# Twenty modulation pieces of a two-layer block: from TensorE matmuls to VectorE multiply-adds

## The chip, the cores and the metric

One of the eight cores of a Trainium2 chip runs the whole program. The metric is the device time in microseconds, the median of several runs; the kernel before has 3454.66 us (three runs, 3452.32 to 3454.87).

## What is computed

Two layers of a transformer-like block over a latent stream (1024 tokens of 1024 features) and a context stream (256 tokens). Layer 0 mixes with two kinds of attention, layer 1 with a long convolution and a state-space scan. Every layer scales, shifts and gates by a modulation that depends on a conditioning vector alone:

```
cond_x = jax.nn.silu(c)[:, None, :]
cond_c = jax.nn.silu(c_ctx)
for i in range(DEPTH):
    need_ctx = i < DEPTH - 1
    mx = jnp.split(cond_x @ ada_w[i] + ada_b[i], 6, axis=-1)
    mc = jnp.split(cond_c @ ada_w[i] + ada_b[i], 6, axis=-1)
    hx = modulate(rms_norm(x, g[0]), mx[0], mx[1])
    hc = modulate(rms_norm(ctx, g[0]), mc[0], mc[1])
    ...
    x = x + mx[2] * rms_norm(ox, g[1])
    x = x + mx[5] * rms_norm(sq_relu_mlp(modulate(rms_norm(x, g[2]), mx[3], mx[4]), ff_w1[i], ff_w2[i]), g[3])
```

A modulation is a vector of 1024 times a matrix of 1024 x 6144 for each stream and layer. All arithmetic is float32; large products are split into a rounded high part and a low part and take three matmuls.

## The kernel before

The program runs in stages that end with a barrier of all engines: the opening (norm of the input, `opening`), the attention projections (`project_attention`, `project_low`, `project_up`), `attention`, `out_and_mlp` of layer 0, and layer 1. Each engine has its own program, written out by hand, and the engines meet by semaphores.

The matrix `ada_w` of a layer is cut into 12 pieces of 512 columns, two for each of the six parts (shift, scale and gate of the mixer, then of the MLP). The class `Modulation` makes a piece: SP loads 2 MB (`load`, L132), TensorE multiplies it by the conditioning in four column groups of 32 (`multiply`, L143, eight matmuls of 512 columns), ScalarE copies the result (`copy`, L153), TensorE turns it so that features lie on partitions (`turn`, L162, four matmuls of two columns), and VectorE adds the bias and folds in the norm's gain (`bias`, L173 to L181). Ten pieces of layer 0 are made in the opening, the first four before the first norm can be scaled, the other six between its steps (`AFTER`). The remaining two and all 12 of layer 1 are made in `project_attention`, one in each of 14 steps.

In the opening the tokens are three chunks (512, 512, 256). For each, ScalarE squares the eight feature tiles (L266), TensorE adds them up (L241), ScalarE takes the root by Ln and Exp (L273, L275), VectorE scales (L322), ScalarE shifts and rounds (L284), VectorE takes the rest (L327).

In `project_attention` a step is one weight tile and one chunk: 24 product matmuls (L396), the turn of the last step's piece, the multiplication of this step's piece, then the sum of squares by head of the last unit (L476) and the rotation matmul of the unit before (L483). Ln and Exp (L519, L521) and the gain product (L540) lie between those two.

`attention` runs over 176 slots of 128 keys: eight head pairs, in each two blocks of 512 queries with ten slots and one of 256 with two. In a slot TensorE makes scores (L1140 or L1137 and L1138, with L1143), ScalarE their exponents (L1238), TensorE the values (L1153), and GpSimd adds the exponents up (L1313). Five slots of exponents are kept, so an exponent waits for the add five slots back. Beside this, for a later block, TensorE makes leading scores (L1176 to L1180) into one buffer of three PSUM banks and VectorE takes their maximum (L1280); each waits for the other. At the end of a block TensorE adds up the accumulated exponents over partitions (L1199), and VectorE makes the final product (L1287). GpSimd's first add of a block waits for the sum of the block but one before.

`out_and_mlp` walks over steps of one weight tile: 24 for the output projection, 192 for the MLP (64 a chunk), 12 for the next layer's first projection. ScalarE rounds each weight tile (L1648) and VectorE splits it (L1741), two steps ahead; in an MLP step VectorE then makes the hidden product (L1828, L1831) or adds a result (L1841).

Of the kernel before, what the change touches and what calls it, by code (L numbers as in the profile page):

```python
# [23 lines left out]
P = 128  # L24
# [82 lines left out]
class Modulation:  # L107


    SLOTS = 3  # L110

    def __init__(self, nc, g, d, mem, sems, pieces, banks):
        self.g, self.w_in, self.order, self.banks = g, sems[:3], pieces, banks
        self.sel_in, self.made, self.copied, self.turned, self.biased, self.folded = sems[3:]
# [70 lines left out]
ADA_FIRST = [(0, piece) for piece in (2, 3, 0, 1, 4, 5, 6, 7, 8, 9)]  # L185
ADA_LATER = [(0, piece) for piece in (10, 11)] + [(1, piece) for piece in range(ADA_PIECES)]


def opening(nc, g, d):
# [9 lines left out]
    names += " ada_in0 ada_in1 ada_in2 sel_in made copied turned biased folded"  # L199
    with stage(nc, names) as (mem, sems):  # L200
# [4 lines left out]
        A = len(ADA_FIRST)  # L205
# [4 lines left out]
        AFTER = {6: 4, 9: 5, 12: 6, 15: 7, 18: 8, 21: 9}  # L210
        with nc.Block() as block:
            @block.sync
            def _(sp):
# [14 lines left out]
                for i in range(NEEDED, A):  # L228
                    ada.load(sp, i)
# [5 lines left out]
            def _(pe):  # L235
# [15 lines left out]
                for i in range(NEEDED, A):  # L251
                    ada.multiply(pe, i)
                    ada.turn(pe, i)
                    if i == NEEDED:
                        add_squares(2)

            @block.scalar
            def _(act):
                def of_x(c):
                    a, n = spans[c]  # L260
                    act.wait_ge(x_in[c], 16)
                    for k in range(KT):
# [14 lines left out]
                def shift(c, tiles):  # L277
# [3 lines left out]
                    for k in tiles:  # L281
# [3 lines left out]
                        if q + 1 in AFTER:  # L285
                            ada.copy(act, AFTER[q + 1])

# [8 lines left out]
                of_x(1)  # L296
                shift(0, range(0, 4))
                root(1)
                shift(0, range(4, KT))
                of_x(2)  # L300
                shift(1, range(0, 4))
                root(2)
                shift(1, range(4, KT))
# [3 lines left out]
            def _(dve):  # L307
# [7 lines left out]
                for c, (a, n) in enumerate(spans):  # L315
                    dve.wait_ge(rstd, c + 1)
                    for k in range(KT + LAG):
# [6 lines left out]
                        if k >= LAG:  # L324
# [4 lines left out]
                            if q - LAG + 1 in AFTER:  # L329
                                ada.bias(dve, AFTER[q - LAG + 1])  # L330

# [68 lines left out]
def project_attention(nc, g, d, sc):  # L400
# [11 lines left out]
    names += " ada_in0 ada_in1 ada_in2 sel_in made copied turned biased folded"  # L412
# [3 lines left out]
    with stage(nc, names) as (mem, sems):  # L416
        tabs_in, product, raw_out, squared, meaned, logged, rstd, normed, rotated, halves, roped, res_rounded, res_split = sems[4:17]
        stored = sems[17:19]
        ada = Modulation(nc, g, d, mem, sems[19:], ADA_LATER, (7,))
# [5 lines left out]
        with nc.Block() as block:  # L425
            @block.sync
            def _(sp):
                ada.load_selector(sp)
                for dst, src in ((by_head, "by_head"), (swap, "swap_a"), (cos, "cos_a"), (sin, "sin_a")):
                    sp.dma_start(dst[:], d[src]).then_inc(tabs_in, 16)  # L430
                for i in range(ada.SLOTS):
                    ada.load(sp, i)
                ada.load(sp, ada.SLOTS)
                for u, (t, a, n) in enumerate(units):
                    ada.load(sp, u + 1 + ada.SLOTS)
# [13 lines left out]
            def _(pe):  # L449
# [8 lines left out]
                for step in range(U + 2):  # L458
# [9 lines left out]
                    ada.turn(pe, step - 1)  # L468
                    ada.multiply(pe, step)
# [21 lines left out]
            def _(act):  # L491
                act.preload_act_table_set("natural_log_exp_and_others")
                ring.round_piece(act, 0)
                for step in range(U + 3):
                    ada.copy(act, step - 1)
# [28 lines left out]
            def _(dve):  # L524
                ring.split_piece(dve, 0)
                dve.wait_ge(tabs_in, 64)
                for step in range(1, U + 3):
                    ada.bias(dve, step - 1)
# [428 lines left out]
def attention(nc, g, sc, out, w_next):  # L957
# [7 lines left out]
    PAIRS, RING, LAG, WIDE, CYCLE = 8, 5, 2, 512, 22  # L965
    BLOCKS = ((0, 512, 0, KTILES), (512, 512, 0, KTILES), (1024, 256, LAT // P, KTILES))
# [56 lines left out]
    names = ("w_in w_rounded w_split late_stored lead_in0 lead_in1 rest_in0 rest_in1 ranked maxed rowed row_copied row_put0 row_put1 scored exped valued added evicted spread logged inverse finished")  # L1023
    with stage(nc, names) as (mem, sems):
        w_in, w_rounded, w_split, late_stored, sems = *sems[:4], sems[4:]
# [10 lines left out]
        flat = g.ps[:, S_BANK:S_BANK + 3, :].rearrange("p b n -> p (b n)")  # L1036
        put_by = [32 * ((u + 1) // 2) for u in range(U)]

        with nc.Block() as block:
            @block.sync  # L1040
            def _(sp):
# [61 lines left out]
                for i in range(START, N):  # L1103
                    if i in row_at:
                        put_rows(row_at[i])
# [16 lines left out]
            def _(pe):  # L1122
# [60 lines left out]
                def rows_of(u):  # L1183
# [4 lines left out]
                    if sums_before_row[u]:  # L1188
                        pe.wait_ge(logged, sums_before_row[u])
                    pe.matmul(g.ps[0:n, ROW_BANK, 0:P], neg_max[:, u % 2, 0:n], g.ident[:], start=True, stop=True).then_inc(rowed, 1)  # L1190

                def sums_of(u):
# [4 lines left out]
                    pe.wait_ge(row_copied, rows_before_sum[u])  # L1197
                    for h in range(2):
# [3 lines left out]
                for i in range(START, N + LAG + 4):  # L1202
                    if 0 <= i < N:
                        scores_of(i)
                    if i % 2 == 0:
                        continue
                    if i - 1 in rank_at:
# [4 lines left out]
                    for x in (i - 1, i):  # L1212
                        if x in row_at:
                            rows_of(row_at[x])
                    if i in rank_at:
                        leading_scores(rank_at[i])
                    for x in (i - 1, i):
                        if x - LAG - 2 in final:
                            sums_of(final.index(x - LAG - 2))

            @block.scalar
            def _(act):
# [32 lines left out]
                for i in range(START, N + LAG + 4):  # L1255
                    if 0 <= i < N:
                        exponents(i)
                    if i - 1 in row_at:
                        copy_rows(row_at[i - 1])
                    if i - LAG in final:  # L1260
# [9 lines left out]
            def _(dve):  # L1270
# [45 lines left out]
def out_and_mlp(nc, g, src, w_out, w_ff, x_from, x_mid, x_to, layer, norm_to, tokens, ring, w_next=None, next_to=None, narrow_next=None, w_after=()):  # L1316
# [16 lines left out]
    units = [(i, half) for i, (c, e, j) in enumerate(steps) for half in range(1 if e is None or (c is not None and j < HT) else 2)]  # L1333
# [1983 lines left out]
```

## Time and profile before

| | us |
|---|---|
| median of three runs | 3454.66 |
| profiled execution, its span | 3457.7 |
| TensorE matmuls busy in it | 3317.7 (96%) |
| VectorE busy | 1818.6 (53%) |
| ScalarE busy | 1291.3 (37%) |
| GpSimd busy | 691.5 (20%) |

The profile is one execution on the chip. Busy matmuls are pipelined, so the record of one overlaps the next; the distance between starts tells what one costs. In square brackets stands the idle time of an engine ahead of an instruction, and after the arrow what ended it. PEclk is the granted TensorE clock as a share of its upper level.

### The profile page before, as it was taken

The numbers are of one execution on the slowest core, as the hardware profiler recorded it, in microseconds if no ns is written. First come the engines' busy times: TensorE is split into PE (matmuls) and PEld (weight loads), VectorE is DVE, ScalarE is ACT, GpSimd is POOL, SyncE is SP. The second block draws the span as 40 slices with busy tenths as digits, with TensorE's granted clock in tenths as the row PEclk, the third lists the DMA queues.
The fourth block names the chain that finished last, engine by engine and source line by source line (L and its number), as shares of the span: only waits on it lengthen the run. The fifth ranks groups of instructions, "written<-read, shape, count | busy, mean of one in ns | idle before, by whom it ended". The sixth has DMA issues, their size and how long they took to land. (4 is left out here: it accounts for less than half of the span.)

```text
span 3457.7 us, 39533 instructions
## 1 busy us (share of the span) xinstructions
PE 3317.7 (96%) x15472; PEld 2443.2 (71%) x15472; DVE 1818.6 (53%) x2304; ACT 1291.3 (37%) x2118; POOL 691.5 (20%) x383
## 2 busy tenths in 40 slices
PE   6999999999999999999999999898999999999998
PEld 3666444555788888888889878652456788888886
DVE  3233544433555544554586444588576654445444
ACT  4333344445553333333454223452113532233332
POOL 0000478667331101300120100110011320002001
PEclk8999999999999999999999999999999999999999
DMA  8753533321253333433465311102513333333333
GB/s 329 290 214 103 179 65 77 77 61 48 98 171 127 112 97 97 146 98 96 131 195 175 113 62 39 51 1 101 203 49 109 132 126 97 98 98 117 121 98 104
DMA packets 134552, 406.62 MB, mean 118 GB/s; under 512 B 24153, under 2 KB 38265, under 8 KB 130016
## 3 DMA queue, kind: packets, MB, share of 16 engines
q1 hardware_dynamic: 134368, 404.11, 36.1%
q8 instruction: 123, 2.02, 0.2%
q14 instruction: 61, 0.50, 0.0%
HBM read 345.05 MB, written 58.92 MB: 117 GB/s over the span
## 5 line engine op out<-in xcount | busy, mean ns | idle before, releaser
L1598 PE MATMUL psum<-hid_high,w_high_and_low 128*128 128x512 f32 (+1 forms) x1536 | 416.3, 356 | 11.7 <-DVE hid_low L1831 9.4
L1581 PE MATMUL psum<-h_high,w_high_and_low 128*128 128x512 f32 (+1 forms) x1536 | 415.6, 356 | 0.7 <-DVE w_high_and_low L1741 0.7
L1648 ACT ACTIVATE w_high_and_low<-w_raw 128x1024 fp32r<-128x1024 f32 x226 | 238.6, 1056 | 342.3 <-PE psum L1598 238.8
L1853 POOL TENSOR_TENSOR squares_then_rstd_of_out<-squares_then_rstd_of_out,square_out 128x512 f32<-128x512 f32 (+1 forms) x69 | 103.2, 1495 | 1277.1 <-ACT square_out L1663 1277.1
L1741 DVE TENSOR_TENSOR w_high_and_low<-w_raw,w_high_and_low 128x1024 fp32r<-128x1024 f32 x226 | 285.7, 1265 | 90.9 <-ACT w_high_and_low L1648 90.2
L1313 POOL TENSOR_TENSOR probs_added<-probs_added,probs_turned 128x1024 f32<-128x1024 f32 x128 | 308.1, 2407 | 66.6 <-ACT probs_turned L1238 54.0
L1598 PEld LDWEIGHTS psum<-hid_high,w_high_and_low 128*128 128x128 f32 x1536 | 274.2, 190 | 54.5 <-DVE hid_low L1831 7.8
L1581 PEld LDWEIGHTS psum<-h_high,w_high_and_low 128*128 128x128 f32 x1536 | 273.1, 189 | 42.5 <-DVE w_high_and_low L1741 1.3
L1280 DVE TENSOR_REDUCE row_max<-psum 128x1 f32<-128x1280 f32 x120 | 179.0, 1492 | 228.5 <-PE psum L1176 137.2
L1828 DVE TENSOR_TENSOR hid_high<-hid_relu_and_square 128x512 fp32r<-128x512 f32 (+1 forms) x160 | 111.5, 697 | 351.3 <-ACT hid_relu_and_square L1731 351.2
L1598 PE MATMUL psum<-hid_low,w_high_and_low 128*128 128x512 f32 (+1 forms) x768 | 272.2, 354 | 0.0
L1581 PE MATMUL psum<-h_low,w_high_and_low 128*128 128x512 f32 (+1 forms) x768 | 271.7, 354 | 0.0
L1238 ACT ACTIVATE probs_turned<-psum 128x512 f32<-128x512 f32 (+1 forms) x352 | 189.3, 577 | 198.1 <-PE psum L1143 183.9
L1731 ACT ACTIVATE hid_relu_and_square<-psum 128x512 f32<-128x512 f32 (+1 forms) x160 | 88.5, 553 | 409.9 <-PE psum L1581 409.8
L1581 PE MATMUL psum<-h_high,first_w_high_and_low 128*128 128x512 f32 x688 | 218.1, 391 | 0.0
L1598 PE MATMUL psum<-hid_high,first_w_high_and_low 128*128 128x512 f32 x672 | 211.8, 390 | 0.0
L1153 PE MATMUL psum<-probs_turned,v_pair 128*64 128x512 f32 (+1 forms) x704 | 164.8, 589 | 0.8 <-ACT attended L1245 0.8
L1581 PEld LDWEIGHTS psum<-h_low,w_high_and_low 128*128 128x128 f32 x768 | 145.2, 189 | 21.2 <-issue 1.2
L1598 PEld LDWEIGHTS psum<-hid_low,w_high_and_low 128*128 128x128 f32 x768 | 145.9, 190 | 20.2 <-issue 0.2
L1648 ACT ACTIVATE first_w_high_and_low<-w_raw 128x1024 fp32r<-128x1024 f32 x94 | 99.0, 1053 | 161.2 <-PE psum L1598 157.7
L1841 DVE TENSOR_TENSOR mixed<-mixed,psum 128x512 f32<-128x512 f32 (+1 forms) x168 | 97.7, 596 | 109.8 <-PE psum L1598 109.5
L1581 PEld LDWEIGHTS psum<-h_high,first_w_high_and_low 128*128 128x128 f32 x688 | 129.2, 188 | 29.9 <-issue 0.5
(472 smaller groups left out, 6713.0 us busy)
## 6 DMA issues: line engine op xcount, KB each, us to landing
w_raw<-in_ff_w_dram SPq DMA_DIRECT2D x320, 512.0 KB, 3.6
ada_ring<-in_ada_w_dram SPq DMA_DIRECT2D x24, 2048.0 KB, 9.8
w_raw<-in_w_out_dram SPq DMA_DIRECT2D x38, 512.0 KB, 3.5
scratch_spectra<-spectrum_out SPq DMA_DIRECT2D x32, 256.0 KB, 2.0
filter_ring<-scratch_spectra SPq DMA_DIRECT2D x16, 512.0 KB, 3.9
stream_in<-scratch_x SPq DMA_DIRECT2D x27, 256.0 KB, 4.4
w_raw<-in_w_hy_dram SPq DMA_DIRECT2D x12, 512.0 KB, 3.9
scratch_hyena<-mixed SPq DMA_DIRECT2D x12, 512.0 KB, 2.6
```

The costliest lines, as they stand in the source:

```text
L1153: mm = pe.matmul(g.ps[64 * h:64 * h + 64, V_BANK, 0:nq], v[:, pair % 2, kt, h, :], pt[:, i % RING, h, 0:nq], start=(kt == lo), stop=(kt == ...
L1238: act.activation(pt[:, i % RING, h, 0:nq], g.ps[:, T_BANKS[(2 * i + h) % 3], 0:nq], ACT.Exp).then_inc(exped, 1)
L1280: dve.tensor_reduce(neg_max[:, u % 2, 4 * h + t:4 * h + t + 1], flat[:, 0:TOK], AX.X, ALU.max, negate=True).then_inc(maxed, 1)
L1313: pool.tensor_tensor(total, old, pt[:, i % RING, :, 0:nq], ALU.add).then_inc(added, 1)
L1581: mm = pe.matmul(bank[:, 0:n], x[i % SLOTS][:, k, :], y[:, k, a:a + n], start=(k == 0 and m == 0), stop=(k == KT - 1 and m == 2))
L1598: mm = pe.matmul(bank[:, 0:n], x[i % SLOTS][:, 2 * k + half, :], y[:, k, 0:n], start=(k == 0 and m == 0), stop=(k == HT - 1 and m == 2))
L1648: act.activation(w_hi[i % SLOTS], raw[i % 2], ACT.Copy).then_inc(w_rounded, 1)
L1731: act.activation(relu[:, v % 2, 0:n], g.ps[:, u % BANKS, 0:n], ACT.Relu).then_inc(up_free, 1)
L1741: dve.tensor_tensor(w_lo[i % SLOTS], raw[i % 2], w_hi[i % SLOTS], ALU.subtract).then_inc(w_split, 1)
L1828: dve.tensor_tensor(hid_hi[:, j, 0:n], relu[:, v % 2, 0:n], relu[:, v % 2, 0:n], ALU.mult).then_inc(hid_rounded, 1)
L1841: dve.tensor_tensor(out[:, m, a:a + n], out[:, m, a:a + n], g.ps[:, u % BANKS, 0:n], ALU.add).then_inc(down_free, 1)
L1853: pool.tensor_tensor(acc_out[:, q % 2, 0:n], acc_out[:, q % 2, 0:n], sq_out[:, v % 2, 0:n], ALU.add).then_inc(added_out, 1)
```

## The change

Four pieces of layer 0 (shift and scale of the mixer) are still made in the opening, in the old way, with four slots for loads in place of three. The other 20 pieces are made by a new class `ModulationRows` in eight batches. A piece is cut into eight granules of 128 features (256 KB each, loaded one by one). For each granule and stream VectorE multiplies the granule by the conditioning's column (a number for each partition) and adds it to a running total: one instruction of 128 x 512, here called a row. After 32 rows of a batch TensorE adds four totals up over partitions (`add_up`, four matmuls in four column groups), ScalarE copies, TensorE turns, VectorE adds the bias and the gains.

Layer 0's eight pieces are four batches in `attention`, with rows spread evenly over slots and sums at slots 41, 85, 129 and 173, in the PSUM bank that the row transposes and sums share. Layer 1's twelve are four batches in `out_and_mlp`, two rows a step in steps with little else for VectorE; the last two batches are made for the latent stream alone. Nothing is left of the modulation in `project_attention`. In the opening ScalarE's squares and shifts stand by turns, where they stood in groups.

```diff
-ADA_FIRST = [(0, piece) for piece in (2, 3, 0, 1, 4, 5, 6, 7, 8, 9)]
-ADA_LATER = [(0, piece) for piece in (10, 11)] + [(1, piece) for piece in range(ADA_PIECES)]
+ADA_FIRST = [(0, piece) for piece in (2, 3, 0, 1)]
+BOTH, LATENT = (0, 1), (0,)
+ADA_IN_ATTENTION = [(0, (4, 5), BOTH), (0, (6, 7), BOTH), (0, (8, 9), BOTH), (0, (10, 11), BOTH)]
+ADA_IN_MLP = [(1, (2, 3), BOTH), (1, (0, 1), BOTH)] + [(1, (4, 5, 6, 7), LATENT), (1, (8, 9, 10, 11), LATENT)]
+class ModulationRows:
...
+    def load(self, sp, m):
+        b, piece, k = self.granules[m]
+        if m >= self.slots:
+            sp.wait_ge(self.stepped, self.rows_by[m - self.slots])
+        sp.dma_start(self.w[:, m % self.slots, :], self.src[self.batches[b][0] * ADA_PIECES + piece][:, k, :]).then_inc(self.w_in[m % self.slots], 16)
+
+    def add(self, dve, r):
...
+        if s == streams[0]:
+            dve.wait_ge(self.w_in[m % self.slots], 16 * (m // self.slots + 1))
+        if k == 0:
+            if b:
+                dve.wait_ge(self.summed, b)
+            dve.tensor_scalar(total, w, scale, None, ALU.mult).then_inc(self.stepped, 1)
+        else:
+            dve.wait_ge(self.stepped, self.row_no[m - 1, s] + 1)
+            dve.scalar_tensor_tensor(out=total, in0=w, scalar=scale, in1=total, op0=ALU.mult, op1=ALU.add).then_inc(self.stepped, 1)
+
+    def add_up(self, pe, b, bank):
+        pe.wait_ge(self.stepped, self.batch_rows[b])
+        for x in range(4):
+            mm = pe.matmul(bank[32 * x:32 * x + 32, :], self.g.ones[:, 0:32], self.total[:, x, :], start=True, stop=True, tile_position=(0, 32 * x))
+        mm.then_inc(self.summed, 1)
...
 opening, TensorE and ScalarE
-                for i in range(NEEDED, A):
-                    ada.multiply(pe, i)
-                    ada.turn(pe, i)
...
-                of_x(1)
-                shift(0, range(0, 4))
+                shift(0, (0, 1))
+                for k in range(KT):
+                    of_x(1, (k,))
+                    if k + 2 < KT:
+                        shift(0, (k + 2,))
                 root(1)
...
 project_attention, TensorE
-                    ada.turn(pe, step - 1)
-                    ada.multiply(pe, step)
...
 attention
+        for b, at in enumerate(ADA_SUMS):
+            calm = range(ADA_SUMS[b - 1] + 1 if b else 2, at)
+            for x in range(32):
+                ada_rows_at.setdefault(calm[x * len(calm) // 32], []).append(32 * b + x)
...
+                    if i in ADA_SUMS:
+                        pe.wait_ge(row_copied, rows_until(i - 1))
+                        pe.wait_ge(logged, sums_until(i - 1))
+                        ada.add_up(pe, ADA_SUMS.index(i), ada_bank)
+                    if i - 2 in ADA_SUMS:
+                        ada.turn(pe, ADA_SUMS.index(i - 2), ada_bank)
...
                     if i - LAG - 4 in final:
                         finish(final.index(i - LAG - 4))
+                    if i - 3 in ADA_SUMS:
+                        ada.bias(dve, ADA_SUMS.index(i - 3), ada_bank)
+                    for r in ada_rows_at.get(i, ()):
+                        ada.add(dve, r)
...
 out_and_mlp
+    norm_beside = [(0, 3), (KT + 1, KT + 5), (26, 35), (46, 55), (88, 96), (99, 108), (152, 300)]
+    calm = [i for i in range(N) if not any(a <= i < b for a, b in norm_beside) and (steps[i][1] is None or steps[i][2] != HT - 1)]
...
                     split_weights(i + 2)
+                    for r in rows_at.get(i, ()):
+                        ada.add(dve, r)
...
+                    if i - 1 in sums_at:
+                        ada.turn(pe, sums_at[i - 1], bank_of(i - 1))
+                    if i in sums_at:
+                        bank_for(unit_of[i, "ada"])
+                        ada.add_up(pe, sums_at[i], bank_of(i))
```

In the opening, on ScalarE, the squares of the second chunk (`norm_square_x`) stood ahead of the first chunk's shifts (`h_high`), before:

```order
L266 ACTIVATE norm_square_x<-x 128x512 x8
L273 ACTIVATE rstd_x<-psum,epsilon 128x512
L275 ACTIVATE rstd_x<-rstd_x 128x512
L153 ACTIVATE ada_rows<-psum 128x512 x4
L266 ACTIVATE norm_square_x<-x 128x512 x8
L284 ACTIVATE h_high<-norm_scaled,modulation 128x512 x4
```

and the same place on ScalarE after the change:

```order
L346 ACTIVATE rstd_x<-psum,epsilon 128x512
L348 ACTIVATE rstd_x<-rstd_x 128x512
L153 ACTIVATE ada_rows<-psum 128x512 x4
L357 ACTIVATE h_high<-norm_scaled,modulation 128x512 x2
L339 ACTIVATE norm_square_x<-x 128x512
L357 ACTIVATE h_high<-norm_scaled,modulation 128x512
```

Squares and shifts now stand by turns up to the second root.

In the projection, on TensorE, between the products of the third and the fourth step, before (`a_sq` goes into the sums by head, `a_nrm` into the rotation):

```order
L396 MATMUL psum<-h_high,w_low 128x256
L162 MATMUL psum<-group_selector,ada_rows 128x2 x4
L143 MATMUL psum<-ada_ring,conditioning 32x512 x8
L476 MATMUL psum<-a_sq,ones_by_head 128x512
L483 MATMUL psum<-a_nrm,swap_halves 128x512
L396 MATMUL psum<-h_high,w_high 128x512
```

and on TensorE at the same place after:

```order
L467 MATMUL psum<-h_low,w_high 128x256
L467 MATMUL psum<-h_high,w_low 128x256
L538 MATMUL psum<-a_sq,ones_by_head 128x512
L545 MATMUL psum<-a_nrm,swap_halves 128x512
L467 MATMUL psum<-h_high,w_high 128x512
```

The turn and the multiplication are gone from between the product and the sums.

In attention, on VectorE, around the maximum of a 256-query block, before (`row_max` is a maximum, `mixed` the final product):

```order
L1280 TENSOR_REDUCE row_max<-psum 128x1 x2
L1287 TENSOR_TENSOR mixed<-attended,sums_inverse 128x256
L1278 TENSOR_REDUCE row_max<-psum 128x4
L1280 TENSOR_REDUCE row_max<-psum 128x1 x7
L1287 TENSOR_TENSOR mixed<-attended,sums_inverse 128x512
```

and on VectorE at such a place after (`ada_rows_added` is a total, `ada_rows_in` a granule):

```order
L1370 TENSOR_REDUCE row_max<-psum 128x1
L1377 TENSOR_TENSOR mixed<-attended,sums_inverse 128x256
L225 SCALAR_TENSOR_TENSOR ada_rows_added<-ada_rows_in,conditioning,ada_rows_added 128x512 x2
L1368 TENSOR_REDUCE row_max<-psum 128x4
L225 SCALAR_TENSOR_TENSOR ada_rows_added<-ada_rows_in,conditioning,ada_rows_added 128x512
L1370 TENSOR_REDUCE row_max<-psum 128x1
```

Rows, with two inputs from SBUF, now stand between the maxima; the seven maxima that stood in a run are parted by them in the same way.

## Rows read from the trace of the kernel before

**Rows 1.** Stretches: length; busy (count) of PE, PEld, DVE, ACT, POOL; PEclk; DMA

```profile
85.60:236.00 150.40, 143.36 (x852) 95.48 (x852) 51.13 (x100) 50.62 (x94) 0.00 (x0) 0.98 0.69 264
...
383.00:624.00 241.00, 236.85 (x1026) 114.36 (x1025) 115.65 (x82) 111.85 (x229) 184.13 (x79) 0.98 0.35 75
624.00:873.00 249.00, 243.88 (x1082) 141.34 (x1080) 95.50 (x72) 118.12 (x220) 171.79 (x74) 1.00 0.24 59
```

**Rows 2.** Timeline of the opening: start, duration, engine, instruction, [idle before <- what ended it]

```profile
37.35 2.19 ACT L266 ACTIVATE norm_square_x<-x 128x512 f32<-128x512 f32 x4 [3.82 <-DMA x<-in_x_dram]
...
48.36 0.63 ACT L275 ACTIVATE rstd_x<-rstd_x 128x512 f32<-128x512 f32 x1
...
54.17 2.07 DVE L322 SCALAR_TENSOR_TENSOR norm_scaled<-x,modulation,rstd_x 128x512 f32<-128x512 f32 x3
```

**Rows 3.** Timeline of VectorE, end of the opening and start of the projection

```profile
79.26 0.17 DVE L173 TENSOR_TENSOR modulation<-psum,small_vectors 128x8 f32<-128x8 f32 x1 [2.98 <-PE psum L162]
...
79.95 1.27 DVE L327 SCALAR_TENSOR_TENSOR h_low<-norm_scaled,modulation,h_high 128x256 fp32r<-128x256 f32 x3
...
114.66 0.75 DVE L540 SCALAR_TENSOR_TENSOR a_nrm<-a_raw,small_vectors,a_rs 128x512 f32<-128x512 f32 x1 [4.41 <-ACT a_rs L521]
```

**Rows 4.** Timeline of TensorE, first product and the second step boundary of the projection

```profile
85.67 0.80 PE L396 MATMUL psum<-h_high,w_high 128*128 128x512 f32 x1 [6.44 <-DVE w_low L385]
...
101.82 0.95 PE L162 MATMUL psum<-group_selector,ada_rows 128*128 128x2 f32 x8
103.20 1.92 PE L143 MATMUL psum<-ada_ring,conditioning 128*32 128x512 f32 x16 [0.42 <-DVE modulation L173]
105.05 1.13 PE L476 MATMUL psum<-a_sq,ones_by_head 128*128 128x512 f32 x2
```

**Rows 5.** Groups by line, 83 to 290 us: count, busy, mean ns, idle before

```profile
L143 PE MATMUL psum<-ada_ring,conditioning 128*32 128x512 f32 x224 | 26.9, 597 | 5.2 <-DVE modulation L173 4.6 <-DMA ada_ring<-in_ada_w_dram 0.6
```

**Rows 6.** Timeline of ScalarE in the projection

```profile
155.67 1.06 ACT L379 ACTIVATE w_high<-w_raw 128x1024 fp32r<-128x1024 f32 x1 [3.14 <-DMA w_raw<-in_w_qk_dram]
...
161.56 0.69 ACT L519 ACTIVATE a_rs<-psum,epsilon 128x512 f32<-128x512 f32 x1 [2.51 <-PE psum L476]
162.28 0.63 ACT L521 ACTIVATE a_rs<-a_rs 128x512 f32<-128x512 f32 x1
```

**Rows 7.** Timeline of VectorE in attention, second head pair

```profile
508.98 1.55 DVE L1287 TENSOR_TENSOR mixed<-attended,sums_inverse 128x512 f32<-128x512 f32 x1
...
528.07 1.49 DVE L1280 TENSOR_REDUCE row_max<-psum 128x1 f32<-128x1280 f32 x1 [0.92 <-PE psum L1180]
530.78 1.49 DVE L1280 TENSOR_REDUCE row_max<-psum 128x1 f32<-128x1280 f32 x1 [1.21 <-PE psum L1180]
```

**Rows 8.** Timeline of GpSimd over the same stretch

```profile
502.56 2.38 POOL L1313 TENSOR_TENSOR probs_added<-probs_turned 128x1024 f32<-128x1024 f32 x1 [6.21 <-PE psum L1199]
505.08 20.25 POOL L1313 TENSOR_TENSOR probs_added<-probs_added,probs_turned 128x1024 f32<-128x1024 f32 x8
...
529.99 4.87 POOL L1313 TENSOR_TENSOR probs_added<-probs_added,probs_turned 128x1024 f32<-128x1024 f32 x2 [1.78 <-ACT probs_turned L1238]
```

**Rows 9.** Timeline of VectorE in attention, fifth head pair and after

```profile
690.15 0.68 DVE L1287 TENSOR_TENSOR mixed<-attended,sums_inverse 128x512 f32<-128x512 f32 x1
...
710.38 1.49 DVE L1280 TENSOR_REDUCE row_max<-psum 128x1 f32<-128x1280 f32 x1 [1.89 <-PE psum L1176]
713.02 1.49 DVE L1280 TENSOR_REDUCE row_max<-psum 128x1 f32<-128x1280 f32 x1 [1.16 <-PE psum L1176]
```

**Rows 10.** Timeline of GpSimd over the same stretch as the last group

```profile
691.62 4.90 POOL L1313 TENSOR_TENSOR probs_added<-probs_added,probs_turned 128x1024 f32<-128x1024 f32 x2 [1.56 <-ACT probs_turned L1238]
```

**Rows 11.** Timeline of VectorE in the MLP of layer 0

```profile
1222.96 0.69 DVE L1828 TENSOR_TENSOR hid_high<-hid_relu_and_square 128x512 fp32r<-128x512 f32 x1 [2.48 <-ACT hid_relu_and_square L1731]
...
1224.58 1.23 DVE L1741 TENSOR_TENSOR w_high_and_low<-w_raw,w_high_and_low 128x1024 fp32r<-128x1024 f32 x1 [0.19 <-ACT w_high_and_low L1648]
1228.40 0.69 DVE L1828 TENSOR_TENSOR hid_high<-hid_relu_and_square 128x512 fp32r<-128x512 f32 x1 [2.60 <-ACT hid_relu_and_square L1731]
```

More of the change, by code:

```diff
@@ L954, in _, with attention @@
                     pool.tensor_tensor(res[:, r % 2, 0:n], t1[:, r % 2, 0:n], t2[:, r % 2, 0:n], ALU.add).then_inc(added, 1)
-def attention(nc, g, sc, out, w_next):
+def attention(nc, g, d, sc, out, w_next):
     PAIRS, RING, LAG, WIDE, CYCLE = 8, 5, 2, 512, 22
+    ADA_SUMS = [CYCLE * pair + 19 for pair in (1, 3, 5, 7)]
     BLOCKS = ((0, 512, 0, KTILES), (512, 512, 0, KTILES), (1024, 256, LAT // P, KTILES))
@@ L1332, in out_and_mlp @@
     N = len(steps)
-    units = [(i, half) for i, (c, e, j) in enumerate(steps) for half in range(1 if e is None or (c is not None and j < HT) else 2)]
+    ADA = ADA_IN_MLP if ada_d else []
+    norm_beside = [(0, 3), (KT + 1, KT + 5), (26, 35), (46, 55), (88, 96), (99, 108), (152, 300)]
+    calm = [i for i in range(N) if not any(a <= i < b for a, b in norm_beside) and (steps[i][1] is None or steps[i][2] != HT - 1)]
+    rows_at, sums_at, at, r = {}, {}, 0, 0
+    for b, (of_layer, of_pieces, streams) in enumerate(ADA):
+        left = list(range(r, r + 32))
+        r += len(left)
+        while left:
+            take = 2
+            rows_at[calm[at]], left = left[:take], left[take:]
+            at += 1
+        sums_at[calm[at]] = b
+        at += 1
+    units = []
+    for i, (c, e, j) in enumerate(steps):
+        units += [(i, half) for half in range(1 if e is None or (c is not None and j < HT) else 2)]
+        if i in sums_at:
+            units.append((i, "ada"))
     unit_of = {x: u for u, x in enumerate(units)}
-    through = [unit_of.get((i, 1), unit_of[i, 0]) + 1 for i in range(N)]
+    made_by = [sum(1 for i, half in units[:u + 1] if half != "ada") for u in range(len(units))]
+    through = [made_by[unit_of.get((i, 1), unit_of[i, 0])] for i in range(N)]
     def kind(i):
@@ L1339, in kind @@
         return "next" if c is None else "out" if e is None else "up" if j < HT else "down"
-    released = {"out": 0, "up": 0, "down": 0, "next": 0}
+    released = {"out": 0, "up": 0, "down": 0, "next": 0, "ada": 0}
     release = []
     for i, half in units:
-        released[kind(i)] += 1
-        release.append((kind(i), released[kind(i)]))
+        what = "ada" if half == "ada" else kind(i)
+        released[what] += 1
+        release.append((what, released[what]))
     def at_step(c, e, j):
@@ L1405, in out_and_mlp @@
              "up_free hid_squared hid_rounded hid_split down_free next_out stepped convolved next_stored0 next_stored1 x_last")
-    with stage(nc, names) as (mem, sems):
+    ada_names = " ada_in0 ada_in1 ada_stepped ada_summed ada_copied ada_turned ada_biased ada_folded" if ADA else ""
+    with stage(nc, names + ada_names) as (mem, sems):
+        if ADA:
+            ada = ModulationRows(nc, g, ada_d, mem, sems[-8:], ADA, 2)
+            sems = sems[:-8]
+            loads_at = {}
+            for m in range(len(ada.granules)):
+                done = ada.rows_by[m - ada.slots] - 1 if m >= ada.slots else None
+                loads_at.setdefault(0 if done is None else min(i for i in rows_at if rows_at[i][-1] >= done) + 1, []).append(m)
+            of_norm = [b for b, (of_layer, of_pieces, streams) in enumerate(ADA) if of_pieces[0] < 4]
+            bank_of = lambda i: g.ps[:, unit_of[i, "ada"] % BANKS, :]
         w_in, x_in, x_first, x_stored = sems[0:2], sems[13:16], sems[16], sems[19:21]
```

147 lines of the change are left out of this document (104 added, 43 removed).

## The prediction, on record before the changed kernel ran

> **What bounds the kernel now.** I read the busy time of each engine by stage first, then the timeline of one repeating cycle in each stage that the change touches. In the projection (85.6 to 236 us) and in attention's two halves (to 624, to 873) TensorE is busy for 95% of the time and more, while VectorE is busy for half of it or less [rows 1]. So work taken from TensorE in the projection should shorten it, and work given to VectorE costs only what its free time can't hide. Three places matter.
>
> The opening ends with VectorE at 81.2 us (79.95 and 1.27) [rows 3]. Its second chunk starts at 54.17 although its root was ready at 48.36 and 0.63, 49.0 [rows 2]; near the end it waits 2.98 us for a modulation piece [rows 3]. TensorE begins the projection at 85.67, 4.4 us after VectorE's last instruction [rows 4].
>
> In the projection every step ends with four turning matmuls (L162, from 101.82), a wait for the bias, eight modulation matmuls (L143, from 103.20), and only at 105.05 the next useful matmul [rows 4]: 3.23 us a step, on TensorE, with no other work in it. The 224 records are 14 pieces of 16 [rows 5].
>
> In attention TensorE and VectorE hand one score buffer back and forth: a leading score, its maximum (1.49 us), the next leading score. VectorE's idle time ahead of a maximum is 0.92 and 1.21 us by turns [rows 7], so a cycle of two slots is 2 x 1.49 + 0.92 + 1.21 = 5.11 us in the first four head pairs. In the last four it is 2 x 1.49 + 1.89 + 1.16 = 6.03 us [rows 9]. GpSimd adds probabilities beside it: eight adds take 20.25 us without a gap, two take 4.87 [rows 8], so 2 x 2.44 = 4.87 us of the 5.11 are GpSimd's.
>
> **The opening.** What goes: six of ten pieces with their loads, copies and biases. What stays late is the root of the second chunk: TensorE's sums hang on the x tile that lands at 37.35 [rows 2], and that is queued behind the same four pieces, so the root still comes at 49.0. From there the new order on ScalarE puts a square and a shift by turns, so VectorE can go on without a stop: 16 instructions at 2.07/3 = 0.69 [rows 2], 11.0 us, to 60.1; then the third chunk, 16 at 1.27/3 = 0.42 [rows 3], 6.8 us, to 67.0. ScalarE needs less for the pair than VectorE's 1.38 us (its Exp of the same width is 0.63 [rows 2]), and covers its squares with that. Gain 81.2 - 67.0 = **14.2 us** (bounds 9, if the third root is late as now, and 15).
>
> **The projection.** 13 step boundaries of 3.23 us [rows 4] are 42.0; the first multiplication has no turn before it (105.05 - 103.20 = 1.85) and the last turn stands alone (0.95): together **44.8 us**. What is late next? The chain from the sums matmul over Ln (0.69), Exp (0.63) [rows 6] and the gain product (0.75) [rows 3], 2.1 us, to the rotation matmul a step later. Between the two TensorE has the 24 product matmuls of the next step, as many as fill the 5.44 us step of out_and_mlp [rows 11], or half of that for a chunk of 256, and two single matmuls, so the chain stays hidden. ScalarE's wait of 3.14 us for a weight tile [rows 6] came from a modulation piece ahead of it in the same queue and should go. SP loses 15 loads here, and what it is left with stands earlier. Bounds: 30, if half of that chain comes out after all (rival (c)), and 46.
>
> **TensorE's new work.** Each of the eight batches brings four matmuls over 512 columns in four column groups, half of the 1.85 us, and one turn of 0.95 us, with the 0.4 us that now lies between the turn and the next multiplication [rows 4]: 2.25 us. Four batches in attention are **9 us**, four in out_and_mlp **9 us**, all on the path, since TensorE is never free there (bounds 7 and 14 each). In attention the sums use the bank of the row transposes; those wait for the bias on VectorE, which stands ahead of the next maximum, so I add nothing for that.
>
> **The rows in attention.** 128 rows of 512, each one more VectorE instruction between two maxima, about three in every four slots (32 in 43). Free of others such a row is 0.68 us [rows 9] and would fit into 0.92 and 1.21. But the one two-input instruction that VectorE has there now, the final product, takes 1.55 us when GpSimd is adding and 0.68 when it is not: at 508.98 it ends at 510.53, 0.4 us after the end of an add of the run that began at 505.08 (505.08 + 2 x 20.25/8 = 510.14) [rows 7 to 9]. So it waited until the add was over, and GpSimd's next add was held in turn. The Trainium skill, SBUF — State Buffer, section Who interferes with whom, states this as a rule: a VectorE instruction with two SBUF inputs and a GpSimd instruction that reads SBUF take one port in turns, and the later one is blocked for the whole of the other. By that rule the sum is the one I take here, without it that of rival (a); the 1.55 against 0.68 agrees with it.
>
> If rows and adds take turns, a cycle with two rows lasts at least two adds and two rows, 4.87 + 1.36 = 6.23 us, one with a single row 5.55. In the first four pairs that is 1.12 and 0.44 over 5.11, at three rows in two cycles 0.78 on the average. A pair has 17 maxima, eight such cycles; in about two of them GpSimd still waits for a sum (6.21 us once a pair [rows 8]) and rows pass freely. So 6 x 4 x 0.78 = **19 us**. In the last four pairs GpSimd has gaps (1.56 us idle before two adds of 4.90 [rows 10]); only cycles with two rows are longer than 6.03, by 0.2, half of 32 cycles: **3 us**. Bounds: nothing if all rows fit; 32 x 1.12 = 36 in the first half and 12 in the second if every cycle has its two rows in the way. I take the middle, since the measured 1.55 is the nearest row.
>
> **The rows in out_and_mlp.** Two rows a step are 1.4 us; VectorE idles 2.60 us ahead of its hidden product in each step of 5.44 (1222.96 to 1228.40) [rows 11], and GpSimd is mostly idle, so they are hidden. The weight split stands ahead of them (1224.58 [rows 11]) and is two steps early. The granules are loaded by SP behind the weights, one or two of 256 KB a step. I put this at **0**; if the cover failed, half of a row in each of 64 steps would be 22 us, but nothing in the trace asks for it, so I carry 5 into the range.
>
> **The sum.** -14.2 - 44.8 + 9 + 9 + 19 + 3 = **-19 us**. The profiled execution has a span of 3457.7 us, 3 us over the median of the runs, 3454.66; I take the difference against the median: **3436 us**.
>
> **Rivals.** (a) Rows hide fully: the idle 0.92 and 1.21 hold 0.68, and the wait falls on GpSimd, which can lag some slots behind. Then attention costs 9 alone: -41, 3414 us. Against it speaks the 1.55. (b) Slower: rows and adds take turns nearly everywhere. A row of 1.55 overruns the mean idle time of 1.07 by 0.48 us, and VectorE is in order, so the next maximum and the leading score behind it are late by that; 128 x 0.48 = 61 instead of 22: +20, 3475 us. It decides from 41 us, 0.32 us a row. For it speaks that GpSimd is needed for 4.87 of 5.11 us in the first half; against it the gaps in the second half and that free rows also exist. (c) The projection gives less, because the Ln, Exp and gain chain comes out from under the shorter step: at 2.1 us in each of 14 steps 29 us are lost, at half of that 14.5: 3450 us. Against it speaks the product's 5.44 us.
>
> **How the numbers follow.** Forecast 0.48, (a) 0.24, (b) 0.16, (c) 0.12. The range runs from 3410, (a)'s 3414 with the small bounds of the first two terms, to 3465: there the forecast with its contention at 36 + 12 instead of 22 ends (3462), (c) is inside, and most of (b) is left out. A measurement of this kernel can tell about 0.2%, 7 us, from no change. Faster by more: most of the forecast, all of (a), a little of (c), 0.69. Within it: the forecast's upper part and most of (c), 0.17. Slower: (b) and the upper tail, 0.14.
>
> **What would show it.** The opening's last VectorE instruction near 67 instead of 81.2, TensorE's first projection matmul near 71; step boundaries in the projection without the 3.2 us; maxima in the first four pairs about 0.8 us a cycle further apart, row instructions between 0.7 and 3 us long there with GpSimd's adds held beside them, and near 0.7 in out_and_mlp, with no new wait of TensorE there but the eight sums. Wrong would be rows at 0.7 throughout (a), a first half longer by over 40 us (b), or a rotation matmul that waits for the gain product (c).

## The result, and the profile after

The changed kernel takes 3473.86 us, the kernel before 3454.76 in the same comparison: a ratio of 1.0056, with an interval of 1.0041 to 1.007. It is slower by 19 us where 19 us less were forecast. The profiled execution has a span of 3477.0 us against 3457.7; the changed kernel's four times run from 3470.69 to 3478.82, and the profiled one is the longest. From barrier to barrier, in the two profiled executions (us):

| stage | before | after | difference | forecast |
|---|---|---|---|---|
| opening | 81.9 | 68.3 | -13.6 | -14.2 |
| `project_attention` | 156.9 | 109.3 | -47.6 | -44.8 |
| `project_low`, `project_up` | 138.2 | 136.1 | -2.1 | 0 |
| `attention` | 496.1 | 558.0 | +61.9 | +31 (9 + 19 + 3) |
| `out_and_mlp` of layer 0 | 1165.6 | 1180.5 | +14.9 | +9 |
| layer 1 | 1418.9 | 1424.9 | +6.0 | 0 |

Timeline after, of VectorE at the end of the opening, then of TensorE at the first product and at a step boundary of the projection (start, duration):

```profile
66.27 1.27 DVE L400 SCALAR_TENSOR_TENSOR h_low<-norm_scaled,modulation,h_high 128x256 fp32r<-128x256 f32 x3
...
71.98 0.79 PE L467 MATMUL psum<-h_high,w_high 128*128 128x512 f32 x1 [11.86 <-DVE w_low L456]
...
88.09 0.28 PE L467 MATMUL psum<-h_high,w_low 128*128 128x256 f32 x1
88.21 1.02 PE L538 MATMUL psum<-a_sq,ones_by_head 128*128 128x512 f32 x2
89.08 1.02 PE L545 MATMUL psum<-a_nrm,swap_halves 128*128 128x512 f32 x2
89.53 0.80 PE L467 MATMUL psum<-h_high,w_high 128*128 128x512 f32 x1
```

VectorE ends at 67.5 (81.2 before, [rows 3]) and TensorE begins at 72.0 (85.67, [rows 4]). At the boundary the sums follow the products without a gap, and the rotation needs no wait: the 3.2 us of [rows 4] are gone.

Stretches after (length; busy and count of PE, PEld, DVE, ACT, POOL; PEclk; DMA): attention's two halves, parted at the same instruction as before, the whole, and out_and_mlp.

```profile
313.60:596.30 282.70, 254.68 (x1070) 123.17 (x1071) 213.81 (x155) 115.78 (x233) 194.29 (x79) 0.94 0.42 105
596.30:871.60 275.30, 259.85 (x1114) 147.16 (x1112) 202.96 (x136) 118.59 (x222) 177.07 (x74) 0.96 0.30 79
...
313.60:871.60 558.00, 514.53 (x2182) 270.33 (x2182) 416.76 (x290) 234.37 (x455) 371.36 (x152) 0.95 0.36 93
871.60:2052.10 1180.50, 1157.89 (x5944) 979.33 (x5944) 746.73 (x966) 456.98 (x663) 185.44 (x116) 1.00 0.46 145
```

and the same of the kernel before:

```profile
377.00:624.10 247.10, 241.25 (x1038) 117.37 (x1039) 118.74 (x84) 114.32 (x231) 184.20 (x79) 0.97 0.36 82
624.10:873.10 249.00, 243.78 (x1082) 141.27 (x1080) 95.41 (x72) 118.12 (x220) 171.72 (x73) 1.00 0.24 59
...
377.00:873.10 496.10, 485.02 (x2118) 258.64 (x2118) 214.14 (x155) 232.44 (x451) 355.92 (x152) 0.98 0.30 70
873.10:2038.70 1165.60, 1148.86 (x5880) 976.06 (x5880) 659.01 (x830) 454.86 (x659) 181.07 (x116) 1.00 0.40 126
```

The first half is 35.6 us longer, the second 26.3. TensorE is busy 29.5 us longer, with 64 more matmuls at a lower granted clock, and idle for 43.5 us in place of 11.1. Groups by shape, VectorE in attention after (count, busy, mean ns, idle before), and below it who waited for whom on TensorE there (total us, times, longest):

```profile
L225 DVE SCALAR_TENSOR_TENSOR ada_rows_added<-ada_rows_in,conditioning,ada_rows_added 128x512 f32<-128x512 f32 x112 | 188.1, 1694 | 0.0
L222 DVE TENSOR_SCALAR ada_rows_added<-ada_rows_in,conditioning 128x512 f32<-128x512 f32 x16 | 9.2, 577 | 0.0
```

```profile
PE psum L1256 <- DVE row_max L1370: 15.2, 11, 2.3
PE psum L1270 <- DVE row_max L1370: 14.3, 6, 3.5
PE psum L1254 <- DVE row_max L1370: 4.4, 9, 0.7
PE psum L1270 <- DVE row_max L1368: 3.5, 2, 2.5
```

The mean of the 128 rows is (188.1 + 9.2)/128 = 1.54 us, just the 1.55 that one two-input instruction took in [rows 7]. TensorE's waits for a maximum add up to 37.4 of its 43.5 idle us. One place shows how that reaches TensorE (timeline after, TensorE, VectorE, GpSimd):

```profile
637.19 1.94 PE L1231 MATMUL psum<-probs_turned,v_pair 128*64 128x512 f32 x8
642.65 0.60 PE L1270 MATMUL psum<-identity,row_max 128*8 128x128 f32 x2 [3.52 <-DVE row_max L1370]
...
634.88 1.48 DVE L1370 TENSOR_REDUCE row_max<-psum 128x1 f32<-128x1280 f32 x1
636.28 2.16 DVE L1377 TENSOR_TENSOR mixed<-attended,sums_inverse 128x512 f32<-128x512 f32 x1
638.37 2.83 DVE L225 SCALAR_TENSOR_TENSOR ada_rows_added<-ada_rows_in,conditioning,ada_rows_added 128x512 f32<-128x512 f32 x1
641.12 1.48 DVE L1370 TENSOR_REDUCE row_max<-psum 128x1 f32<-128x1280 f32 x1
642.52 1.40 DVE L225 SCALAR_TENSOR_TENSOR ada_rows_added<-ada_rows_in,conditioning,ada_rows_added 128x512 f32<-128x512 f32 x2
...
635.52 5.13 POOL L1407 TENSOR_TENSOR probs_added<-probs_added,probs_turned 128x1024 f32<-128x1024 f32 x2 [1.11 <-ACT probs_turned L1326]
```

While GpSimd makes two adds (635.52 to 640.65), the final product takes 2.16 us and the row 2.83. After the adds two rows take 1.40 together. The last maximum of the block is late, TensorE idles 3.52 us for it, and then (stretches, same columns as above):

```profile
631.80:641.80 10.00, 7.13 (x30) 3.66 (x26) 10.00 (x6) 2.39 (x4) 7.45 (x4) 1.00 0.00 0
641.80:652.00 10.20, 9.35 (x22) 4.69 (x22) 2.52 (x4) 2.53 (x5) 4.70 (x2) 0.50 0.17 52
652.00:662.00 10.00, 9.61 (x51) 6.21 (x49) 4.74 (x4) 4.76 (x10) 1.27 (x1) 1.00 0.09 28
```

From 641.8, within the idle time, the granted clock is at its lower level, 1.2 GHz, for 10.2 us, though TensorE is busy for 9.35 of them: 22 matmuls, where the stretch before has 30 in 7.13 us. The same happens once more, after an equal idle time that ends at 789.23: the clock is 0.50 from 788.6 to 798.8. Shorter idle times are followed by the lower clock in some places and not in others: after 2.33 us, ended at 470.7, the clock is 0.50 from 471.2 to 478.0; after 2.30 us, ended at 400.2, it stays at 1.00.

### The profile page after: what moved, and what is told of

Read it like the earlier page. It is cut to its first block and busy times, and to the rows that moved or that the text cites. A ratio compares the mean times of both kernels' runs of the same rounds, so it can differ in the third digit from the quotient of the medians.

```text
span 3477.0 us, 39369 instructions
## 1 busy us (share of the span) xinstructions
PE 3299.3 (95%) x15120; PEld 2427.1 (70%) x15120; DVE 2102.4 (60%) x2548; ACT 1284.0 (37%) x2106; POOL 711.2 (20%) x383
## 5 line engine op out<-in xcount | busy, mean ns | idle before, releaser
L1407 POOL TENSOR_TENSOR probs_added<-probs_added,probs_turned 128x1024 f32<-128x1024 f32 x128 | 322.6, 2521 | 94.2 <-ACT probs_turned L1326 82.0
L225 DVE SCALAR_TENSOR_TENSOR ada_rows_added<-ada_rows_in,conditioning,ada_rows_added 128x512 f32<-128x512 f32 x224 | 273.9, 1240 | 4.0 <-DMA ada_rows_in<-in_ada_w_dram 0.7
L1231 PE MATMUL psum<-probs_turned,v_pair 128*64 128x512 f32 (+1 forms) x704 | 172.5, 613 | 0.8 <-ACT attended L1333 0.8
## 6 DMA issues: line engine op xcount, KB each, us to landing
ada_ring<-in_ada_w_dram SPq DMA_DIRECT2D x4, 2048.0 KB, 16.8
```

The costliest lines, as they stand in the source:

```text
L225: dve.scalar_tensor_tensor(out=total, in0=w, scalar=scale, in1=total, op0=ALU.mult, op1=ALU.add).then_inc(self.stepped, 1)
L1231: mm = pe.matmul(g.ps[64 * h:64 * h + 64, V_BANK, 0:nq], v[:, pair % 2, kt, h, :], pt[:, i % RING, h, 0:nq], start=(kt == lo), stop=(kt == ...
L1407: pool.tensor_tensor(total, old, pt[:, i % RING, :, 0:nq], ALU.add).then_inc(added, 1)
```

## The experiments

**Theory A**: a row has two SBUF inputs and is held until the add that GpSimd has under way is over; what stands behind it on VectorE is late. **Theory B**: 128 rows of 0.74 us are more work than VectorE has room for between the maxima.

**Short rows.** In attention the 112 rows with a running total cover 16 columns; most of the sums of layer 0's eight pieces are left out:

```diff
+            n = 16 if layer == 0 else BANK
-            dve.scalar_tensor_tensor(out=total, in0=w, ...
+            dve.scalar_tensor_tensor(out=total[:, 0:n], in0=w[:, 0:n], ...
```

> The changed kernel, with 112 of the 128 rows of attention cut from 512 columns to 16 (those with k over 0; the other columns of layer 0's eight pieces are left out of the sums). Every row keeps its place, its waits and its load. Theory A: a row has two SBUF inputs and is held until the add that GpSimd has under way ends, whatever the row's own width. Then the short rows run from about 0.1 us (free) to about 2.2 us (the measured 2.89 less the 0.65 us that are cut), some 60 of 112 are held, and the attention stage, 558 us in the changed kernel and 496 before, stays over 525 us; the time is about 3440 to 3460 us. Theory B: it is VectorE's own work, 0.74 us a row, that finds no room between the maxima. Then the short rows take about 0.1 us each, attention falls to about 505 us (496 and the sums on TensorE), and the time is about 3420 us.

Measured: 3448.93 us, ratio 0.9979 (0.997 to 0.9988); attention 530.0 us. Groups of VectorE in it:

```profile
L226 DVE SCALAR_TENSOR_TENSOR ada_rows_added<-ada_rows_in,conditioning,ada_rows_added 128x16 f32<-128x16 f32 x112 | 110.6, 1002 | 0.0
```

An instruction of 16 columns takes 1.0 us on the average, from 0.22 to 2.42 us. What it takes is waiting, as A says; but the full width costs another 28 us of the stage.

**One input.** The same rows as a maximum over the granule, with one input and one output column; those sums are left out:

```diff
+            if layer == 0:
+                dve.tensor_reduce(total[:, 0:1], w, AX.X, ALU.max).then_inc(self.stepped, 1)
```

> The changed kernel, with the same 112 rows replaced by a maximum over the granule: full width of 512 columns, one SBUF input in place of two, and an output of one column (the sums of layer 0's eight pieces are left out). Theory A (two SBUF inputs make a row wait for GpSimd's add): every one takes about 0.65 us (estimate: 1.49 us for 1280 columns, in proportion), none is held, GpSimd's adds keep their 2.4 us, and attention falls to 505 to 515 us; the time is about 3420 us. Theory B (VectorE's work between the maxima): nearly as much work as before, so attention stays near 545 us and the time near 3460 us.

Measured: 3425.73 us, ratio 0.991 (0.9896 to 0.9925). Its group, the stretch of attention, and TensorE's waits for a maximum there:

```profile
L226 DVE TENSOR_REDUCE ada_rows_added<-ada_rows_in 128x1 f32<-128x512 f32 x112 | 73.9, 675 | 0.2
```

```profile
313.30:822.00 508.70, 496.77 (x2182) 263.78 (x2182) 293.06 (x290) 233.60 (x455) 356.19 (x152) 0.98 0.39 102
```

```profile
PE psum L1259 <- DVE row_max L1373: 4.9, 5, 1.6
PE psum L1257 <- DVE row_max L1373: 2.3, 4, 0.6
```

Full width, 0.675 us each, none held (0.669 to 0.686), and attention is 49.3 us shorter: B is out. TensorE waits 7.2 us for maxima in place of 37.4. The stretch also parts the loss. With the new sums and turns TensorE is busy for 496.8 - 485.0 = 11.8 us more. The rows cost 49.3: the same 2182 matmuls take 514.5 - 496.8 = 17.8 us longer, and TensorE idles 31.5 us more (43.5 against 11.9). The 17.8 fit the lower clock: an estimate from PEclk is 5% of 558.0 us less 2% of 508.7, 17.7 us.

**Adds in halves.** Each of GpSimd's adds is made as two, one for each head:

```diff
-                    pool.tensor_tensor(total, old, pt[:, i % RING, :, 0:nq], ALU.add).then_inc(added, 1)
+                    new = pt[:, i % RING, :, 0:nq]
+                    pool.tensor_tensor(total[:, 0], old[:, 0], new[:, 0], ALU.add)
+                    pool.tensor_tensor(total[:, 1], old[:, 1], new[:, 1], ALU.add).then_inc(added, 1)
```

> The changed kernel, with each of GpSimd's adds in attention made as two adds of half the width, one for each head; nothing is left out. Theory A: a row is held for at most one add, now about 1.25 us in place of 2.4, so held rows end at 2.0 us in place of 2.89, the mean row in attention falls from 1.55 to about 1.1 us, and attention gets 15 to 30 us shorter, if the second instruction of an add costs GpSimd no more than 0.2 us. Theory B: rows stay as they are and attention stays within 5 us of 558, or gets longer by GpSimd's second instruction.

Measured: 3442.2 us, ratio 0.9963 (0.9949 to 0.9977); attention takes 520.5 us in the profiled execution, 37.5 less. That execution is the shortest of five (3432.97 to 3448.47) and the changed kernel's the longest of four, so the difference of the medians, 31.7 us, is the better figure; it is just above the 15 to 30 expected. But the mean row only fell from 1.54 to (163.2 + 11.6)/128 = 1.37 us:

```profile
L225 DVE SCALAR_TENSOR_TENSOR ada_rows_added<-ada_rows_in,conditioning,ada_rows_added 128x512 f32<-128x512 f32 x112 | 163.2, 1472 | 0.0
L222 DVE TENSOR_SCALAR ada_rows_added<-ada_rows_in,conditioning 128x512 f32<-128x512 f32 x16 | 11.6, 726 | 0.0
```

What fell more is the longest row, from 2.89 to 1.85 us. Rows of 1.8 us overrun VectorE's idle time of 0.92 to 1.21 us [rows 7] by much less than rows of 2.8. So the price seems to lie in the tail more than in the mean; no run changes one without the other. Of the 37.5 us 20.7 are idle time of TensorE; the other 16.8 are its busy time, 497.7 us in this execution as with one input, at PEclk 0.98.

**Out of attention.** Layer 0's four batches go where GpSimd adds nothing; the new class is used as it is:

```diff
+ in project_attention: batch (0, (4, 5), BOTH), three rows a step, bank 7
+ in project_low: batch (0, (6, 7), BOTH), bank 1
+ in project_up: batch (0, (8, 9), BOTH), bank 7
-ADA_IN_MLP = [(1, (2, 3), BOTH), ...
+ADA_IN_MLP = [(0, (10, 11), BOTH), (1, (2, 3), BOTH), ...
```

> Layer 0's four batches are taken out of attention and made where GpSimd adds no probabilities: pieces 4 and 5 in the projection, 6 and 7 in the stage of the low projections, 8 and 9 in the stage of the up projections, 10 and 11 as a fifth batch in out_and_mlp. Nothing is left out. Theory A: rows take 0.74 to 0.75 us everywhere, attention is back at 496 us, the three projection stages get longer by one batch of sums and turns each (2.3 us or a little more), out_and_mlp by 3 to 5 us over the 1180 us that it has in the changed kernel; the time is 3474 - 62 + 7 + 4 = 3423 us. Theory B (rows cost what they are worth in VectorE's time wherever they stand): the projection stages get longer by 10 us and more each, and the time is 3440 us or above.

Measured: 3435.35 us, ratio 0.9938 (0.9923 to 0.9953). Attention is back at 497.0 and the projection takes 110.2, with rows that add to a total at 0.73 to 0.75 us in all three projection stages; but `project_low` takes 81.0 (73.5 in the changed kernel) and `project_up` 79.8 (62.6). VectorE and TensorE around the one long wait in `project_low`, then TensorE's waits in `project_up`:

```profile
227.51 5.38 DVE L227 SCALAR_TENSOR_TENSOR ada_rows_added<-ada_rows_in,conditioning,ada_rows_added 128x512 f32<-128x512 f32 x8
232.81 1.22 DVE L458 TENSOR_TENSOR w_low<-w_raw,w_high 128x1024 fp32r<-128x1024 f32 x1
234.18 0.77 PE L469 MATMUL psum<-h_high,w_high 128*128 128x512 f32 x1 [6.12 <-DVE w_low L458]
...
PE psum L985 <- DVE row_max L1067: 10.0, 4, 4.2
```

In `project_low` the split of a weight tile stands behind eight rows on VectorE: ScalarE has rounded the tile at 227.4, and the split starts only at 232.81. In `project_up` VectorE waits up to 7.2 us for a granule and a maximum stands behind it. Both stages together are 20 us above what A expected (2.3 us more each), by order and loads and not by rows that are held; out_and_mlp, at 1176.3 with its fifth batch, and layer 1 give some of it back, so the total is 12 us above.

**Placed.** Pieces 8 and 9 return to attention, with 32 rows at slots where the trace shows GpSimd waiting, and once more with 32 rows spread evenly; `project_low` loads its weights first:

```diff
+    ADA_SUMS = [173]
+    ADA_AT = (13, 21, 35, 43, 57, 65, 79, 87, 87, 88, 97, 97, 101, 101, 108, 109, 109, 110, ...)
 the even spread:
-                ada_rows_at.setdefault(ADA_AT[x], []).append(32 * b + x)
+                ada_rows_at.setdefault(2 + x * 171 // 32, []).append(32 * b + x)
```

> As the run before, with pieces 8 and 9 back in attention, their 32 rows not spread evenly but at slots where the trace shows GpSimd waiting (28 slots such as the 21st of each pair of the second half, where it idles 1.9 us), and in the stage of the low projections the granules behind the weights in SP's queue. Nothing is left out. Theory A (a row costs only where GpSimd is adding): rows in attention take 0.74 us, at most a few are held, attention takes 497 + 3 = 500 us, the low projections 76 in place of 81.0, the up projections 62.6 in place of 79.8; the profiled span is 3433 - 5 - 17 + 3 = 3414 us. Theory B (rows cost by their number): 32 rows are a quarter of 128, and attention takes 497 + 62/4 = 512 us, the span 3426.

> The run called placed, with the same 32 rows of attention spread evenly over all slots (one in about five slots, up to the 171st), and nothing else changed. Theory A: about half of them meet an add and are held, the mean row is 1.2 to 1.6 us, and attention takes 4 to 10 us more than in the run called placed. Theory B: the place doesn't matter, both within 2 us.

Measured: 3422.56 us, ratio 0.9905 (0.9889 to 0.9922), and 3424.91, ratio 0.9914 (0.9899 to 0.9928). Groups in attention, placed and then even:

```profile
L227 DVE SCALAR_TENSOR_TENSOR ada_rows_added<-ada_rows_in,conditioning,ada_rows_added 128x512 f32<-128x512 f32 x28 | 20.2, 746 | 0.0
```

```profile
L227 DVE SCALAR_TENSOR_TENSOR ada_rows_added<-ada_rows_in,conditioning,ada_rows_added 128x512 f32<-128x512 f32 x28 | 38.0, 1359 | 0.0
```

Placed, no row is held, and attention takes 498.5 us. Spread evenly rows are held as before, but attention takes only 501.3: 2.8 us for 32 rows, below what A expected, where 128 rows cost 49.3. It seems that one held row now and then finds cover, and that held rows in most slots use it up; no run between 32 and 128 rows shows where. The times of the two runs can't be told apart. `project_low` stayed long (83.3, where 76 was expected), though its weights were now loaded first: TensorE waited 7.4 us for a weight split that stood behind ten rows.

**The split first.** One line moved:

```diff
+                    if v == 2:
+                        ring.split_piece(dve, 3)
                     if v in (1, 2):
                         add_rows((10, 22)[v - 1], (22, 32)[v - 1])
...
-                    if v == 2:
-                        ring.split_piece(dve, 3)
```

> The run called placed, with one line moved: in the stage of the low projections VectorE splits the fourth weight tile ahead of ten rows, not behind them. In the run before, TensorE waited 7.4 us for that split, and the stage took 83.3 us, against 73.5 in the changed kernel. Theory: rows that cost nothing in VectorE's time still cost when a weight split that TensorE waits for stands behind them; then the stage falls to about 76 us, all else stays, and the span is 3420 - 7 = 3413 us. If TensorE's wait has another cause (a late load of the weights), the stage stays at 83.

Measured: 3414.54 us, ratio 0.9872 (0.9855 to 0.9888); `project_low` 74.1. This version is 42 us faster than the kernel before and 59 faster than the changed one.

**Another bank.** In the changed kernel:

```diff
-        DT_UNIT = len(units) - 4
+        DT_UNIT = len(units) - 2
```

> The changed kernel with one number changed: the third part of the narrow product at the end of out_and_mlp goes into the PSUM bank of the unit two before the last, not four. In the changed kernel the four new sums turn the order of the six banks by four, so that this part lies in bank 0 and the first product of layer 1 has to wait for ScalarE's copy of it (4.08 us idle, where the kernel before has 1.36, and the clock falls behind it). If that is so, the first stage of layer 1 falls from 168.4 to about 164 us (before: 164.1), and all else stays: 3470 us. The rival, that this stage is longer by chance, by the clock or by what out_and_mlp leaves behind, leaves it at 168.

Measured: 3471.79 us, ratio 1.0046 (1.0031 to 1.0061). TensorE's waits at layer 1's first products, changed kernel and then this one:

```profile
PE psum L467 <- ACT gate L2111: 4.1, 1, 4.1
```

```profile
PE psum L467 <- PEq L92: 1.4, 1, 1.4
```

The stage takes 164.0 us (168.4 in the changed kernel, 164.1 before). The total moved by 2 us, less than its interval; the stage shows it.

**Short rows in out_and_mlp.** As in attention, `n = 16 if layer == 1`; most of the sums of layer 1's pieces are left out.

> The changed kernel, with 112 of the 128 rows of out_and_mlp cut from 512 columns to 16 (most of the sums of layer 1's pieces are left out); sums, turns, loads and waits stay. If the rows there are hidden and the sums on TensorE are what lengthens the stage, out_and_mlp stays at 1174 to 1180 us (before: 1165.6) and the time at about 3472. If rows take their time from TensorE, by the weight split that stands behind them, the stage falls to 1168 us or less and the time to about 3464.

Measured: 3468.66 us, ratio 1.0031 (1.0019 to 1.0044), and for the stage:

```profile
872.10:2043.80 1171.70, 1156.71 (x5944) 979.50 (x5944) 688.13 (x966) 456.73 (x663) 184.32 (x116) 1.00 0.46 146
```

Between the two expectations: 8.8 us shorter than in the changed kernel's profile, though four to seven shorter than in the other kernels with the same rows (1175.6 to 1178.3 us). Sums and turns are 1156.7 - 1148.9 = 7.8 us of TensorE; the rows cost some 4 to 9.

## Why the prediction was wrong, step by step

**The opening and the projection** held: -13.6 and -47.6 us against -14.2 and -44.8, and the chain of rival (c) stayed hidden: TensorE waits once for the gain product, 1.1 us, where it waited 1.0 before.

**The rows in attention** are the step that failed. The mechanism was the one named; its size was not. The text put it at 19 + 3 = 22 us, as "the middle", with 48 as its outer bound; it measured 49.3, and it is rival (b), with its rows of 1.55 us, that came to pass: its 41 us, from which it decides, were passed, though its 61 not reached. That its total, 3475 us, lies 1 us from the measured time is luck: its rows are 12 us too dear, and 11 us that it leaves out elsewhere make up for them. Two things were left out. The sum asked how long GpSimd's adds and the rows take together, and so counted a loss only where GpSimd had no idle time; but a row is held by a single add even where GpSimd is free afterwards, and the maximum behind it and TensorE are late by that. Hence the second half, put at 3 us with a bound of 12 (for which the text has no working: 32 cycles at its 0.2 us are 6), lost 26.3 with its sums. And the lower granted clock, which stands mostly behind TensorE's idle times, was priced nowhere in the sum: 17.8 us of the 49.3.

The rule of the Trainium skill, SBUF — State Buffer, section Who interferes with whom, on which that part leaned, agrees with the runs: the reduction with one SBUF input was never held beside GpSimd's adds (0.669 to 0.686 us), the short rows with two were held for up to 2.42 us. So the forecast had who waits; its sum left out what stands behind the one that waits, which rival (b) names.

**The sums** of 9 us in attention measured 11.8 and those of 9 in out_and_mlp 7.8 on TensorE. A single batch in attention makes TensorE busy for 488.0 us (the run with the split first) against 485.9 with none (out of attention): 2.1, as the forecast's 2.25. So some 3 of the 11.8 are not the sums' own work; the trace with one input has two stretches of 3.4 us at the lower clock that the trace before lacks (from 433.5 and 549.5), and at half speed these would be that much. Each begins within 1.5 us of the end of a batch's turn, with no idle time of TensorE over 0.3 us in the 8 us ahead of it; the other two turns have none, so what brings the clock down there stays open.

**The rows in out_and_mlp**, put at 0 with 5 carried, cost 4 to 9 us.

**Layer 1**, which the text did not speak of, lost 6.0 us, 4.4 of them because four more sums turned the order of six banks, so that the next stage's first product waited for a copy out of bank 0 (4.1 us in place of 1.4, and the matmuls behind it slower); the rest stays open.

From the forecast of -19 to the table's +19.5 it is 38.5 us: rows in attention 27.3, its sums and turns 3.6 (with their waits), out_and_mlp 5.9, layer 1 6.0, opening 0.6, less 2.8 in the projection and 2.1 in the two stages behind it.

## What to carry to other kernels

Before work is given to an engine that is half idle, look at how long one such instruction takes beside the other engine's work, and price the longest against the idle time of one cycle, with what stands behind it in order; means and shares of busy time hide it. Place such work where the other engine waits, keep loads and splits that TensorE waits for ahead of it, and where banks go round by a count, look at where the next stage begins after the count has changed.

## What was not expected of the hardware

The 128x512 multiplication by a column alone (L222), with one tensor input, took 0.47 us free but up to 1.93 us in attention in the run with one-input rows, while the reduction beside it was never held. Two idle times of 3.52 us on TensorE each went with 10.2 us at the lower of its clock's two levels, most of them busy (9.35 and 9.57). And halving GpSimd's adds, which made them 0.36 us longer in sum (1.40 and 1.48 us against 2.52), made the kernel 31.7 us faster.
